# Reordered steps of a sliding-window attention loop in a decoder layer on eight cores

**Trace summary.** How to read it: one execution, slowest core, us unless ns; L and a number is a source line. 1 busy time by engine, 2 the same in 40 slices (tenths; PEclk the granted TensorE clock), 3 DMA queues, 4 the chain that set the end, 5 groups by cost and what they waited for, 6 DMA issues and landing times.

```text
span 1056.3 us, 17110 instructions; the slowest of 8 cores (1049.3 to 1056.3 us)
## 1 busy us (share of the span) xinstructions
PE 1014.4 (96%) x5910; PEld 496.4 (47%) x5910; DVE 589.2 (56%) x1232; ACT 375.4 (36%) x583; POOL 103.2 (10%) x158
## 2 busy tenths in 40 slices
PE   9999989889999999999999998988999999999997
PEld 3455544444444444444444644544444444444443
DVE  6696666644967311444576736665476942124365
ACT  0465665541324300331133756564223331013312
POOL 4120000000110000101223000000001100000023
PEclk9999999999999999999999999998999999999999
DMA  9986242241696710973168622432337086039011
GB/s 158 182 162 113 41 81 41 41 110 40 155 159 144 137 38 1 142 137 80 80 120 139 113 41 45 77 56 56 110 80 160 21 163 117 1 61 170 9 80 80
DMA packets 20630, 98.85 MB, mean 94 GB/s; under 512 B 2369, under 2 KB 3265, under 8 KB 12098
## 3 DMA queue, kind: packets, MB, share of 16 engines
q0 software_dynamic: 13200, 73.14, 40.8%
q1 hardware_dynamic: 7346, 24.61, 6.6%
HBM read 162.50 MB, written 8.39 MB: 162 GB/s over the span
## 4 chain that ended last, share of the span: by engine, by line
PE 90%; DVE 4%; ACT 3%; issue 3%; DVEq 0%; ACTq 0%
PE ps L301 60%; PE ps L625 20%; PE ps L342 3%; PE ps L508 2%; DVE scr L854 1%; ACT scr L1160 1%; PE ps L540 1%; ACT scr L1174 1%; PE ps L495 1%; PE ps L377 1%; PE ps L585 1%; PE ps L643 0%; PE ps L530 0%; PE ps L529 0%; PE ps L308 0%
## 5 line engine op out<-in xcount | busy, mean ns | idle before, releaser
L301 PE MATMUL ps<-reg,ring 128*128 128x512 bf16 x1536 | 349.4, 382 | 1.0 <-DVE reg L923 0.9
L301 PE MATMUL ps<-xT_s,ring 128*128 128x512 bf16 x1104 | 253.9, 380 | 0.0
L301 PEld LDWEIGHTS ps<-reg,ring 128*128 128x128 bf16 x1536 | 148.7, 99 | 176.3 <-issue 8.0
L625 PE MATMUL ps<-ring,reg 128*128 128x512 bf16 x992 | 214.8, 379 | 0.0
L1227 ACT ACTIVATE scr<-ps 128x512 f32<-128x512 f32 x128 | 76.4, 597 | 261.8 <-PE ps L301 261.8
L301 PEld LDWEIGHTS ps<-xT_s,ring 128*128 128x128 bf16 x1104 | 104.1, 98 | 116.1 <-issue 5.3
L625 PEld LDWEIGHTS ps<-ring,reg 128*128 128x128 bf16 x992 | 97.1, 98 | 117.0
L930 DVE SCALAR_TENSOR_TENSOR reg<-ps,scr 128x512 bf16<-128x512 f32 x128 | 88.3, 691 | 114.2 <-ACT scr L1227 114.0
L1139 ACT ACTIVATE scr<-ps,hgate 128x512 f32<-128x512 f32 x64 | 43.9, 687 | 127.0 <-PE ps L301 125.8
L1160 ACT ACTIVATE scr<-scr,amx 128x384 bf16<-128x384 f32 x128 | 71.4, 606 | 36.0 <-DVE amx L858 31.3
L1311 POOL TENSOR_TENSOR lst<-lst,mhalf 128x1 f32<-128x1 f32 x46 | 45.6, 991 | 357.0 <-DVE lst L679 162.1
(11 more groups left out here) (127 smaller groups left out, 883.1 us busy)
## 6 DMA issues: line engine op xcount, KB each, us to landing
ring<-wst POOLq DMA_DIRECT2D x62, 1024.0 KB, 10.8
regK<-x SPq DMA_DIRECT2D x16, 512.0 KB, 5.4
y<-scr SPq DMA_DIRECT2D x15, 512.0 KB, 2.6
lnbuf<-lnrep SPq DMA_DIRECT2D x4, 1024.0 KB, 10.7
xT_s<-xt POOLq DMA_DIRECT2D x2, 1024.0 KB, 21.3
ring<-wz POOLq DMA_DIRECT2D x2, 1024.0 KB, 9.3
ring<-wz POOLq DMA_DIRECT2D x7, 256.0 KB, 16.1
xT_s<-xt POOLq DMA_DIRECT2D x7, 256.0 KB, 15.2
```

The source lines that it names most:

```text
L301: r = eng.matmul(out, lhsT=lhs(k), rhs=rhs(k), start=(k == 0), stop=(k == 7))
L625: r = eng.matmul(ps[:, b + half, :], lhsT=hreg[fi // 8][:, th, fi % 8, bb * 128:bb * 128 + 128], rhs=w[:, fi % 4, half * 512:half * 512 + ...
```

**Old kernel.**

| | before |
|---|---|
| median of three runs | 1058.96 us |
| profiled execution, its own time | 1057.84 us |
| its span (slowest core) | 1056.3 us |
| spans of the eight cores | 1049.3 to 1056.3 us |
| TensorE matmul busy | 1014.4 us (96%) |
| VectorE busy | 589.2 us (56%) |
| ScalarE busy | 375.4 us (36%) |
| GpSimd busy | 103.2 us (10%) |
| granted TensorE clock, slowest core / others | 0.990 / 0.993 to 0.998 |

**Task.**

```python
s = q @ k_band.T / 8 + mask          # (query block, band of keys)
m = max(max(s), sink)
p = exp(s - m)
y = (p / (sum(p) + exp(sink - m))) @ v_band
mix = sigmoid(gate_a) * (y @ W_branch_attn) + sigmoid(gate_g) * (sgu @ W_branch_gmlp)
```

**Modification.**

`attn_T` runs at the end of step t for unit t-6, where it ran near the start of step t for unit t-5; the loop has 38 steps. Each step has one dense unit, and the eight steps with an `attn_T` have a second one in front of it; before, the second ones were spread evenly. On ScalarE the copy of the transposed probabilities stands ahead of the exponentials, and the sink's exponential between the two halves of the fourth unit's. On VectorE the row maximum stands ahead of normalising.

```diff
+def batch_end(t):
+    return t >= 9 and (t - 6) % 4 == 3
 def dense_steps():
...
-    steps, per, done = [], 46.0 / 37.0, 0
-    for t in range(NU + 5):
-        nxt = int(round((t + 1) * per))
-        part = units[done:nxt]
-        done = nxt
-        cut = (len(part) + 1) // 2
-        steps.append((part[:cut], part[cut:]))
-    return steps, units[done:]
+    steps = []
+    for t in range(NU + 6):
+        first, units = units[:1], units[1:]
+        second, units = (units[:1], units[1:]) if batch_end(t) else ([], units)
+        steps.append((first, second))
+    return steps, units
@@ TensorE
-                for t in range(NU + 5):
+                for t in range(NU + 6):
                     if t < NU and t % 2 == 0:
                         scores(t)
-                    if t >= 5 and (t - 5) % 4 == 3:
-                        attn_T(t - 5)
                     for u in STEPS[t][0]:
                         dense(u, 6 + side)
                         side ^= 1
...
                     for u in STEPS[t][1]:
                         dense(u, 6 + side)
                         side ^= 1
+                    if batch_end(t):
+                        attn_T(t - 6)
                     if 0 <= t - 3 < NU:
                         pv(t - 3)
@@ VectorE
-                for t in range(NU + 5):
+                for t in range(NU + 6):
+                    if t < NU:
+                        row_max(t)
                     if 0 <= t - 4 < NU:
                         normalise(t - 4)
-                    if t < NU:
-                        row_max(t)
@@ ScalarE, exps(t)
                     for sub in range(2):
                         eng.activation(out=p16[:, :, sub * 192:sub * 192 + 192], in_=mv[:, sub], func=AF.Exp, bias=mx[:, 8 + 2 * bb + sub:9 + 2 * bb + sub],
                                        scale=0.125).then_inc(a_exp, 1)
-                    if bb == 3:
-                        bt = bes[:, ai, :]
-                        a.wait_ge(p_sink, g * 8 + t // 4 + 1)
-                        if t >= 15:
-                            a.wait_ge(*taken(("V", g, t - 12)))
-                        eng.activation(out=bt[:, 16:32], in_=bt[:, 0:16], func=AF.Exp, scale=-1.0).then_inc(a_bes, 1)
+                        if bb == 3 and sub == 0:
+                            bt = bes[:, ai, :]
+                            a.wait_ge(p_sink, g * 8 + t // 4 + 1)
+                            if t >= 15:
+                                a.wait_ge(*taken(("V", g, t - 12)))
+                            eng.activation(out=bt[:, 16:32], in_=bt[:, 0:16], func=AF.Exp, scale=-1.0).then_inc(a_bes, 1)
@@ ScalarE, loop
-                for t in range(NU + 5):
-                    if t >= 5 and (t - 5) % 4 == 3:
-                        attn_T(t - 5)
+                for t in range(NU + 6):
                     for u in STEPS[t][0]:
                         dense(u)
+                    if 0 <= t - 2 < NU and (t - 2) not in T_ON_DVE:
+                        probs_T(t - 2)
                     if t < NU:
                         exps(t)
-                    if 0 <= t - 2 < NU and (t - 2) not in T_ON_DVE:
-                        probs_T(t - 2)
                     for u in STEPS[t][1]:
                         dense(u)
+                    if batch_end(t):
+                        attn_T(t - 6)
```

**Outcome.** Run time went down by 1.4%.

The changed kernel takes 1042.81 us (median of four runs, 1042.29 to 1043.28) beside 1058.47 us for the kernel before (now also four runs): a ratio of 0.9859, 95% interval 0.9843 to 0.9875, 15.7 us less. Some executions of several kernels, the one before among them, took 1138 to 1227 us with a granted clock of 0.81 to 0.90 on the cores of one die; the ratios leave them out, and the medians would be at most 0.3 us lower without them.

The account below looks back on a forecast made before the run. TensorE was taken to bound the kernel, 1014.4 us busy of 1056.3. From 1059.0 us, 26.5 of row-transpose waits went and 7 of new bank 5 waits came, giving 1039.5, stated as 1039, range 1030 to 1052.

Parts of the forecast that it names:

- What bounded the change, and what it removed: TensorE's row transposes wait 26.5 us in 14 waits for ScalarE's copy at bank 4; nearly all should go.
- What comes back: Values product at bank 5: VectorE waits for scores before normalising in even steps; 3 to 12 us, taken as 7.
- the even steps alone: Bank 5, up to 32 even steps: VectorE needs about 3.0 us against TensorE's 2.9; 0.1 to 0.4 us each with latency.
- the odd steps at nothing: VectorE's new order in odd steps: the forecast sum has no term for waits at bank 5 there.
- the prediction's own sum: Whole kernel: 1059.0 - 26.5 + 7 = 1039.5 us, stated as 1039.
- Costs named for the other side: VectorE too slow for a 2.8 us step, holding TensorE at banks 0 to 3 and 5; 29 us, 1062; slower 0.06.
- The prediction's way to a slower kernel: VectorE's 2.9 us of work cannot follow a 2.8 us step: 0.45 us or more in 64 steps; slower 0.06.
- the new places of the row transposes and dense units at no cost: TensorE's loop: same 46 dense units, the thirty-eighth step adds none, so the sum carries no cost for them.

**Why the prediction was right in its direction and range, and where its terms were off.**

**What bounded the change, and what it removed, was right.** The prediction said that TensorE waited 26.5 us in row transposes for a bank that ScalarE emptied late, and that nearly all of it would go. In the changed kernel the wait is gone. The main cause of the measured gain of 15.7 us is this: 26.5 us of TensorE's waits for ScalarE's copy, and 2.0 us of two small ones, are gone, against 19.7 us of new waits of the values product for VectorE. That makes 8.8 us, and a recovery of TensorE's clock on the slowest cores makes the other 7. Copying before the exponentials, done alone in the kernel before, already gave 1038.8 us, with 8.1 us of these waits left. The changed kernel with the exponentials first again, so that only the row transposes stand behind a second dense unit, had 4.8 us of them left. So the two parts do much the same job twice.

**What comes back was mis-sized: 7 us forecast, 19.7 measured.** The prediction saw that VectorE's row maximum, put ahead of normalising, delays the release of bank 5. It counted this in the even steps alone, where the maximum also has to wait for new scores: 0.1 to 0.4 us in up to 32 steps, 3 to 12 us, taken as 7. The trace has 10.5 us there, in 28 waits, so this part held. What failed is that it put the odd steps at nothing, without a reason: 17 of them, those with one dense unit, wait another 9.2 us. Their scores are ready long before, but VectorE comes out of a copy, and the 1.25 us of the maximum fall on the path to bank 5 when TensorE has only one dense unit to do (1.73 us from its start to that of what follows). With normalising first in even steps and the maximum first only in odd ones, 16 waits of 0.93 us stayed in the odd steps (14.9 us) and the kernel took 1036.6 us. With normalising first in all steps it took 1025.3 us, 17.5 us less than the changed one, with 2.1 us of waits at bank 5. This reordering on VectorE is the part of the change that costs.

**A term was missing: the clock, about 7 us on the slowest core.** The prediction summed waits as if each us of wait were one us of time. On a core with a clock of 0.998 that nearly holds: 9 us fewer waits, 8.6 us shorter. The slowest core, at 0.990, gained 15.5 us. In its trace before, five dense units took 3.10 to 3.51 us where others take 1.89, about half speed: 7.3 us lost. Each was the next dense unit after a wait of 1.99 or 2.21 us, and a core of the same launch without slow units was 7.0 us shorter. Around the first of them the granted clock is 0.91 and 0.87 over two stretches of 8 us, a mean of the levels 2.4 and 1.2 GHz. The Trainium skill, "TensorE: Matmul & The Clock Gate", Part 1, section "What's actually happening", says that a gate passes only part of the clock's pulses, by how busy the engine has been recently; the trace agrees, with its two lengths of the same eight matmuls, one of them only behind long waits. That the waits are what cost the clock was tested: with 128 useless matmuls put into them the kernel before took 1053.1 us instead of 1057.8, all clocks at 0.997 or more, although it does about 28 us more work on TensorE against 24.9 us of waits saved. The variants whose waits in the loop were 1.1 us or shorter all kept 0.997 or more; the one with waits up to 1.6 us fell to 0.994. The length of a wait does not decide alone: the eight waits of 1.77 us of the kernel before were followed by no slow unit, and in the kernel with normalising first in even steps only, two waits of 1.64 us were. Why some cores lose clock to the same waits and others do not, the traces do not say either.

**The errors largely cancelled, which is luck.** The new waits were 12.7 us more than forecast. Against that stand the clock with about 7 us, the two small waits with 2.0, and a median before that was 0.5 us lower with the fourth run. With 19.7 in place of 7 the prediction's own sum would have given 1052.2 us, just past the end of its range of 1030 to 1052; what it left out brought the time back to 1042.8, 4 us above its 1039.

**Costs named for the other side did not come.** The prediction's way to a slower kernel had VectorE too full for a shorter step. With normalising first it kept up with a kernel 17.5 us shorter at the same work, so it was not full. The prediction put the new places of the row transposes and dense units at no cost; what they bring depends on VectorE's order. With the row maximum first, the old places gave 1040.5 us and the new ones 1042.8; with normalising first, the old ones (and the sink's exponential where it was) gave 1038.8 and the new ones 1025.3. How much of these last 13.5 us is the place of the sink's exponential was not tried.

**What to carry to other kernels.**

Where several engines share a small ring of banks, order each engine's step so that what frees a bank the bounding engine wants next comes first: here that was the copy before the exponentials, and normalising before the row maximum. Judge a reordering by each engine's part alone, since a good part can hide the cost of a bad one. When the metric is the slowest of several cores, compare their granted clocks before counting waits: removing waits can be worth more than their length, and only on some cores.

**What was not expected of the hardware.**

Waits of 1.77 to 2.21 us, one in some 15 us, in a loop that keeps TensorE otherwise busy, went with a loss of clock that made the slowest core 7 us longer than the fastest in the profiled launch, and up to 8.3 us in others (spans of 1051.5 to 1057.3 us on the slowest core against 1049.0 to 1050.9 us on the fastest, same kernel). On the slowest core of the profile five of the six waits of 1.99 or 2.21 us were each followed by a dense unit at about half speed, and none of the eight of 1.77 us was. Yet 45 waits of up to 0.8 us, 19.7 us in sum, cost no clock that can be seen (0.997 to 0.999 on every core). Filling the long waits with useless matmuls made the kernel 4.7 us faster.
